# Prompt attention: value products held back until two pairs of turned chunks are ready

## The edit

There are six buffers of turned probabilities, not four. TensorE keeps pairs in a list; when three are in it, the products of the first two are issued together, and the third stays. ScalarE's copy and VectorE's addition of a block stand one block later in their programs, and their loops run one turn more.

```diff
-    PR, PT, LAG = 8, 4, 3
+    PR, PT, LAG = 8, 6, 3
...
-                    for item in behind:
-                        values(item)
-                    behind = pair
-            for item in behind:
-                values(item)
+                    behind.append(pair)
+                    if len(behind) == 3:
+                        for item in behind[0] + behind[1]:
+                            values(item)
+                        behind = behind[2:]
+            for pair in behind:
+                for item in pair:
+                    values(item)
...
-            for g in range(NB + LAG + 1):
+            for g in range(NB + LAG + 2):
...
-                if g > LAG:
-                    keep_low(g - LAG - 1)
+                if g > LAG + 1:
+                    keep_low(g - LAG - 2)
...
-            for g in range(NB + LAG + 1):
+            for g in range(NB + LAG + 2):
...
-                if g > LAG:
-                    join(g - LAG - 1)
+                if g > LAG + 1:
+                    join(g - LAG - 2)
```

## The program it belongs to

```
scores = q @ k.T * MLA_SCALE          # float32, 1024 x 1024 a head, causal
p      = softmax(scores, axis=-1)
y_mla  = p @ v                        # 1024 x 64 a head
```

## Baseline

| what | value |
|---|---|
| time, median of 3 | 1466.48 us (1464.66 to 1468.34) |
| profiled execution: its time, its span | 1468.6 us, 1466.8 us |
| busy over the span: PE, DVE, ACT, POOL | 96%, 48%, 27%, 30% |
| stretch 230 to 250 us, within the prompt attention: PE busy | 19.66 of 20.00 us |
| the same stretch: PEld, DVE, ACT, POOL busy | 14.76, 14.24, 13.10, 13.82 us |
| granted TensorE clock in that stretch | 1.00 |
| waits of PE from 160 to 340 us: scores (L746) for ACT's exponentials (L816) | 4.0 us in 10 waits, longest 1.1 us |
| the only other wait of PE in those 180 us | 0.9 us |

### Profiler output for the unedited kernel

The page is one execution under the profiler, slowest core; times in us unless marked ns, Lnnn a source line. Parts: engine busy times, 40 slices in busy tenths (PEclk is TensorE's granted clock), DMA queues, the critical chain, the costliest instruction groups (busy, mean ns, idle before and its releaser), DMA issues.

```text
span 1466.8 us, 26661 instructions
## 1 busy us (share of the span) xinstructions
PE 1415.1 (96%) x10632; PEld 1267.1 (86%) x10632; DVE 709.3 (48%) x1427; ACT 402.8 (27%) x990; POOL 432.9 (30%) x326
## 2 busy tenths in 40 slices
PE   7999999999978999999999999999999999999997
PEld 7998977777645666679999999999999999999885
DVE  3251357667676676445444522237433372029655
ACT  4322466665442333231111111112111121114100
POOL 3110046774633554022222222222322222227000
PEclk9999999999998999999999999999999999999999
DMA  6261020001453778751221111111111111112321
GB/s 220 98 258 35 0 87 1 1 1 66 146 210 113 245 232 285 297 164 44 50 48 47 44 44 44 44 44 44 51 44 48 46 44 44 44 50 94 116 101 57
DMA packets 110431, 133.90 MB, mean 91 GB/s; under 512 B 13506, under 2 KB 80898, under 8 KB 110308
## 3 DMA queue, kind: packets, MB, share of 16 engines
q1 hardware_dynamic: 100068, 96.55, 21.5%
q0 software_dynamic: 10240, 35.66, 7.2%
HBM read 115.94 MB, written 16.23 MB: 90 GB/s over the span
## 4 chain that ended last, share of the span: by engine, by line
PE 56%; DVE 0%; issue 0%; ACT 0%
PE ps L2068 49%; PE ps L2102 6%; PE ps L2088 1%; DVE p_h L2341 0%; DVE p_h L2338 0%; DVE p_stats L2324 0%; DVE p_h L2321 0%; PE ps L2079 0%; ACT p_rt L2148 0%; DVE p_mv L2327 0%; DVE p_rs L2331 0%; DVE p_ve L2329 0%
## 5 line engine op out<-in xcount | busy, mean ns | idle before, releaser
L2068 PE MATMUL ps<-p_xh,p_wh 128*128 128x352 f32 (+1 forms) x1152 | 377.0, 327 | 0.7 <-PEq L1776 0.7
L2068 PE MATMUL ps<-p_xh,p_wl 128*128 128x352 f32 (+1 forms) x1152 | 377.1, 327 | 0.0
L2068 PE MATMUL ps<-p_xl,p_wh 128*128 128x352 f32 (+1 forms) x1152 | 377.0, 327 | 0.0
L2156 POOL TENSOR_TENSOR p_wl<-p_wr,p_wh 128x512 fp32r<-128x512 f32 x118 | 164.8, 1413 | 517.2 <-DVE p_wh L2174 517.2
L2068 PEld LDWEIGHTS ps<-p_xh,p_wh 128*128 128x128 f32 x1152 | 216.7, 188 | 0.9 <-issue 0.9
L2068 PEld LDWEIGHTS ps<-p_xh,p_wl 128*128 128x128 f32 x1152 | 216.8, 188 | 0.0
L2068 PEld LDWEIGHTS ps<-p_xl,p_wh 128*128 128x128 f32 x1152 | 216.7, 188 | 0.0
L2174 DVE CAST p_wh<-p_wr 128x512 fp32r<-128x512 f32 x118 | 47.6, 437 | 337.1 <-ACT p_stage L2141 248.0
L2141 ACT ACTIVATE p_stage<-ps 128x384 f32<-128x384 f32 x168 | 79.4, 473 | 367.3 <-PE ps L2068 367.3
L904 POOL TENSOR_SCALAR p_pr<-p_pr,p_rec 128x896 f32<-128x896 f32 (+3 forms) x64 | 109.7, 1722 | 143.1 <-DVE p_rec L868 143.0
L2068 PE MATMUL ps<-p_uh,p_wh 128*128 128x352 f32 (+1 forms) x288 | 94.4, 328 | 0.0
(11 more groups left out here) (315 smaller groups left out, 2511.7 us busy)
## 6 DMA issues: line engine op xcount, KB each, us to landing
p_wr<-w_in SPq DMA_DIRECT2D x104, 256.0 KB, 2.9
x_kept<-p_xh SPq DMA_DIRECT2D x8, 544.0 KB, 6.6
x_kept<-p_xl SPq DMA_DIRECT2D x8, 544.0 KB, 6.7
p_xh<-x_kept SPq DMA_DIRECT2D x8, 544.0 KB, 5.2
p_xl<-x_kept SPq DMA_DIRECT2D x8, 544.0 KB, 4.8
p_xs<-x_prompt SPq DMA_DIRECT2D x8, 512.0 KB, 4.0
p_wr<-w_o SPq DMA_DIRECT2D x16, 256.0 KB, 2.8
p_x<-x_prompt SPq DMA_DIRECT2D x8, 512.0 KB, 3.6
```

The costliest lines, as they stand in the source:

```text
L2068: last = pe.matmul(ps[:, g % 8, 0:tn], w[:, v % HL, kt % UK, :], x[:, kt, t0:t0 + tn], start=(kt == 0 and q == 0), stop=(kt == nk - 1 and ...
L2156: nc.gpsimd.tensor_tensor(wl[:, v % HL], wr[:, v % RAW], f32(wh[:, v % HL]), ALU.subtract).then_inc(wl_done, 1)
```

## Forecast, written ahead of the run

The prediction took TensorE to bound the prompt attention (busy 19.66 of 20 us). Its terms, -4.4 + 2.8 + 1.8 + 0.6, sum to about +0.8 us, giving 1467.3 us, between 1462.5 and 1471.

## Measured

Run time stayed within half a per cent, up by 0.27%.

The changed kernel takes 1469.99 us (median of 12 runs, 1467.11 to 1471.98), the kernel before 1465.63 us in its 12 runs beside it. The ratio is 1.0027, with a 95% interval of 1.0018 to 1.0036: about 4 us slower (2.6 to 5.3).

The account below looks back on a forecast made before the run.

Parts of the forecast that it names:

- within 0.3%: Forecast case that the changed kernel's time stays within 0.3% of the kernel before; chance 0.71.
- TensorE sets the pace, and the difference passes to the end: Prompt attention: TensorE busy 19.66 of 20 us, 96% of the span; other stages stay, so the difference reaches the end.
- Switching into and out of the value products costs 0.22 us a group, twenty groups fewer, 4.4 us: Value products in prompt attention: forty groups become about twenty, each saving 0.22 us, 4.4 us less.
- A run that crosses from block 3 to block 2 waits 0.7 us for the bank, the run before it 0.45 us: Every other prompt-attention head: TensorE waits for banks of sums, four times each, adding 2.8 and 1.8 us.
- Waits for exponentials and the like, 0.6 us more: Prompt attention: exponential waits grow where products no longer fill the gap, shrink elsewhere; 0.6 us more.
- The rival that was named for "slower": Bank waits push exponentials and copies back in each such head, doubling their cost: 1472 us; chance of slower 0.15.

## Looking back

### Why the prediction was right in its range, and short in one term

The forecast was 1467.3 us in a range of 1462.5 to 1471, with "within 0.3%" the likeliest; measured were 1469.99 us and a ratio of 1.0027 (1.0018 to 1.0036). The forecast change had the right sign, and its size, +0.8 us, was too small by some 3 us.

The main cause of the measured outcome: a run of four chunks falls so in every second head that TensorE waits there for one of its two banks of sums, 0.83 us in one run and 0.46 in the run before it. Over the stage these waits are 5.5 us, more than the 4.9 us that the merging of the runs saves. With these waits alone taken away and the hold kept (a chunk that opens a third block is carried to the next run, and each sum is copied and added ahead of the second pair's copies) the kernel took 1464.67 us, 5.3 us less, ratio 0.9988 to the kernel before (0.9979 to 0.9997). The largest loss that is left there is the waits at the turned queries.

- *TensorE sets the pace, and the difference passes to the end.* Right: from the first scores to the last value product the stage is 4.4 us longer at equal clock, as much as the medians differ, and what follows takes 1114.5 us before and 1113.7 after.
- *Switching into and out of the value products costs 0.22 us a group, twenty groups fewer, 4.4 us.* Right. Read directly, a run of four chunks is 0.23 us shorter than two groups of two. The period of two heads gives nearly the same. Its waits are 1.14 us before (the short scores start 0.57 us late in each head: 1.28 us from transposes to scores, 0.71 where nothing waits) and 3.21 us after. The period should have grown by 2.07 us and grew by 0.85, so five groups fewer gave 1.22 us, 0.24 each, 4.9 us in all. In a kernel that issues the products at the same three places in every head (four groups fewer and no wait in two heads) the same figures give 39.10 - 1.14 - 0.96 = 37.00 us, and 37.09 was measured. The Trainium skill (TensorEngine Tiling (Array Packing), Key Properties) says that a change of tiling mode drains the TensorE. The products are two 64-column tiles among 128-column matmuls, and the trace is in keeping with it, at about 0.24 us for going in and out; no run here tells the drain from another cost of the change.
- *A run that crosses from block 3 to block 2 waits 0.7 us for the bank, the run before it 0.45 us.* Right in kind and place: 0.83 and 0.46 us, read from the starts of the products. The chain behind the longer one was forecast at 1.35 us (its terms 0.38, 0.42, 0.1 and 0.38 add up to 1.28), and from the last product of block 3 (237.48) to the first of block 2 (238.96) it was 1.48. Each was counted four times, 4.6 us. The trace has the short one four times, the long one three times, and 0.76 and 0.42 us in the last head: 5.5 us.
- *Waits for exponentials and the like, 0.6 us more.* This is the term that failed. It was put down without a count of the waits, and it looked for exponentials only. Their part shrank, from seven waits of 0.57 us to three of 0.53 and one of 0.45, 2.0 us less. But turned queries (transposed by TensorE for the scores to come) share two PSUM banks with turned probabilities, and the products behind them had covered the time in which their halves are taken out. Where no products follow, the next transposes wait, 0.85 and 0.54 us in two heads, three times in the stage, 4.2 us. Once, at the start, transposes wait 1.0 us for GpSimd. Together the term is 3.2 us where 0.6 was forecast. That these waits cost this much is read from the trace and fits the sum; they were not taken away alone. In the kernel with products at the same three places in every head the waits for turned queries are gone together with those for sums, and it took 1460.41 us.

With the measured terms, -4.9 + 5.5 + 3.2 is 3.8 us of the 4.4. The rest, 0.6 us, stays open.

The rival that was named for "slower", bank waits that push the exponentials back and double their own cost, did not come: the waits for exponentials shrank.

The forecast took the later place of the sums for one wait of 0.45 us in every second head, and so it is with the hold. Put alone into the kernel before, with products behind each pair, the later sums took 1484.68 us, ratio 1.0132: the late sums cost far more without the hold than with it.

### What to carry to other kernels

Merging short runs of one kind of matmul pays by what the switch costs (here 0.24 us each), but each run that goes also uncovers what stood in its shadow. Before moving work away from a place, list every wait that it covers there: the bank of the sum, the buffers that another kind of work shares, the exponential.

When the number of items per period (five pairs) and the size of a run (two pairs) do not divide evenly, the run falls on different places in alternate periods, and some are bad. Fixing the places in each period gave up a fifth of the merging and turned a loss of 0.3% into a gain of 0.3%.

Give the instructions that empty a buffer a place in program order by the time at which its writer wants it back: with products behind each pair, one block later cost 19 us by itself.

### What the runs showed of the hardware

The profile's idle time before a matmul is less than the delay from start to start: 0.67 against 0.83 us, 0.30 against 0.46, and before the short scores of the kernel before 0.34 against 0.57, since the matmul ahead is counted busy up to its modelled end. Two value products to the two halves of the columns started mostly 0.01 us apart, and up to 0.04 after a wait. Within a run a pair of them came every 0.21 to 0.22 us, but for the first step, which took 0.23 to 0.27.

Each bank of sums is used to half its columns, so two more sums would fit in the same banks. The Trainium skill (PSUM — Partial Sum Buffer, PSUM bank collisions raise a hardware error) says that two engines must not be in the same bank and the same 32 partitions at once, whatever the columns. By that rule the free half could not be written while a sum in the other is being copied or added, so it would not help in these waits; it was not tried, and no run here shows it.
